# The depthwise convolution as banded matmuls per channel, LayerNorm along the free axis, and queries padded to 128 rows

### What is the reference?

```python
DEPTH, D_MODEL, W_ = 2, 1024, 512          # x: (8, 4096, 1024)
def conv_module(a, conv_w, conv_b, ln_g, ln_b):      # 31 taps, one filter per channel
    ga, gb = jnp.split(a, 2, axis=-1)
    h = ga * jax.nn.sigmoid(gb)
    h = lax.conv_general_dilated(h, conv_w[:, None, :], window_strides=(1,), padding=[(15, 15)],
        dimension_numbers=('NWC', 'WIO', 'NWC'), feature_group_count=512) + conv_b
    return jax.nn.silu(layer_norm(h, ln_g, ln_b))     # LayerNorm over the 512 channels

def hybrid_layer(x, ...):
    h = rms_norm(x, norm_g)
    z = h @ w_in                                      # (T, 1024) @ (1024, 10240)
    a_val, qkv, c_in, d_in, br_gates, merge_logits = jnp.split(z, IN_SPLITS, axis=-1)
    y_a = fourier_mixer(a_val)
    y_b = neighborhood_attention(q, k, v, rpb)        # 8 heads of 64, windows of 8 x 16 on a 64 x 64 grid
    y_c = conv_module(c_in, conv_w, conv_b, conv_ln_g, conv_ln_b)
    y_d = spatial_gating(d_in, sgu_ln_g, sgu_ln_b, sgu_w, sgu_b)
    ys = jnp.stack([y_a, y_b, y_c, y_d], axis=2) * jax.nn.silu(br_gates)
    proj = jnp.einsum('btnw,nwd->btnd', ys, w_branch)
    merged = jnp.sum(jax.nn.sigmoid(merge_logits) * proj, axis=2)
    return x + merged @ w_out
```

### What was edited?

The values of the convolution (`gb`, `ga`) are now made with tokens on partitions and stored to `hc_d` as [token, channel]. 43 windows of 126 tokens (96 outputs and 30 of overlap) are loaded into one tile `X` [127 partitions, 43 windows, 512 channels]; row 127 holds the constant 2. The taps are expanded through DRAM into Toeplitz tiles `Tt`, 32 channels each (126 partitions x 4034 values, 16 loads for a layer), with the bias as the last row. For each of the 512 channels one matmul multiplies its band (128 columns, of which 96 are used) by the channel's 43 columns of `X`, read with a stride of 512 elements. The results, 10 or 11 channels in a PSUM bank, are copied over `X`. Mean and variance come from `bn_stats` along the free axis, the inverse root from GpSimd, and the normalization from ScalarE with a scale and a bias for each partition. Matmuls with a flipped identity then turn the tokens back onto the free axis, in 9 chunks of 480 tokens. The order of the groups changes: all gates 10 come right behind the convolution's values, then 8 of the 32 groups 11 (with the channel matmuls between 72 and 104), then 36 groups 9 mixed with 14 groups 11, then the rest; the attention begins 7 groups before the merge passes, counted to where its first loads are issued. The queries of each head are loaded into tiles whose other 64 rows are zero, and the scores use 128 rows.

```diff
+CW = 96
+CP = CW + 30
+NW = 43
+CT = 506
+TL = 32 * CP + 2
...
-        groups, start = [], []
-        for it in range(12):
-            start.append(len(groups))
-            if it < 8:
-                for g in range(4):
-                    groups += [(7, g, it), (8, g, it)]
+        groups = [(c, g, b) for b in range(8) for g in range(4) for c in (7, 8)]
+        groups += [(10, g, b) for b in range(8) for g in range(4)]
+        gates = [(11, g, b) for b in range(8) for g in range(4)]
+        groups += gates[:8]
+        c0 = len(groups)
+        for j in range(50):
+            if j * 18 // 25 == (j + 1) * 18 // 25:
+                groups.append(gates[8 + j - j * 18 // 25])
             else:
-                for b in (2 * (it - 8), 2 * (it - 8) + 1):
-                    groups += [(10, g, b) for g in range(4)]
-            if 3 <= it < 11:
-                groups += [(9, g, it - 3) for g in range(4)]
-        gb0 = len(groups)
+                groups.append((9, j * 18 // 25 % 4, j * 18 // 25 // 4))
+        groups += gates[22:]
...
         for b in range(8):
-            put(sides, start[b + 2], ("XC", l, b))
+            put(sides, 8 * b + 12, ("XW", l, b))
+        for i in range(3):
+            put(sides, 16 + 4 * i, ("TL", l, i))
+        for i in range(48):
+            j = 72 + (c0 - 72) * i // 48
+            put(sides, j, ("CM", l, i))
+            if i % 3 == 2 and i // 3 + 3 < 16:
+                put(sides, j, ("TL", l, i // 3 + 3))
...
-        ld = gb0 + 9
+        ld = c0 + 42 + 3 + 8 + 4
...
-        if kind in ("v", "n"):
+        if kind in ("v", "n", "gb", "ga"):
...
-    def pe_conv(e, l, b, g):
-        i = l * 32 + 4 * b + g
...
-        for m in range(8):
-            for q in range(4):
-                ins = e.matmul(bank(4 + g % 2)[q * 32:(q + 1) * 32, :], lhsT=Wc[:, 4 * g + q, m, :], rhs=X[b % 2][:, 4 * g + q, 4 * m:4 * m + 512],
-                               start=(m == 0), stop=(m == 7), tile_position=(0, q * 32))
+    def pe_conv(e, l, i):
+        if i == 0:
+            e.wait_ge(s_x, 16 * 9 * (l + 1))
+            e.wait_ge(s_mxd, 64 * (l + 1))
             fourier_over(e, l)
-        else:
-            e.wait_ge(s_cx, 2 * (i - 1))
+        if i % 3 == 0:
+            e.wait_ge(s_tl[i // 3 % 3], 32 * tile_count(l, i // 3))
+        if i >= 4:
+            evacuated(e, l, i - 4)
+        c, n = conv_batch(i)
+        for j in range(n):
+            o = (11 * (i % 3) + j) * CP
+            ins = e.matmul(bank(4 + i % 4)[:, j * NW:(j + 1) * NW], lhsT=Tt[i // 3 % 3][0:CP + 1, o:o + 128], rhs=X[0:CP + 1, :, c + j], start=True, stop=True)
         ins.then_inc(s_cm, 1)
 
-    def pe_conv_stats(e, l, b):
...
-        for g in range(4):
-            e.matmul(bank(6), lhsT=ones512, rhs=cx[b % 2][:, g * 512:(g + 1) * 512], start=(g == 0), stop=(g == 3))
-        for g in range(4):
-            ins = e.matmul(bank(7), lhsT=ones512, rhs=sq[:, g * 512:(g + 1) * 512], start=(g == 0), stop=(g == 3))
+    def pe_conv_transposes(e, l, b, g):
+        e.wait_ge(s_ap, l * NW + windows(b)[-1] + 1)
...
+        for i, n in enumerate(windows(b)):
+            w = min(CW, nt - CW * i)
+            ins = e.matmul(bank(4 + g)[:, CW * i:CW * i + w], lhsT=X[0:CW, n, g * 128:(g + 1) * 128], rhs=flip[0:CW, 0:w], start=True, stop=True)
...
         for h in range(2):
             e.matmul(bank(4 + h)[:, 0:nr * w].rearrange("p (r c) -> p r c", c=w),
-                     lhsT=qt[t % 3][64 * h:64 * h + 64, hp * 128:(hp + 1) * 128],
-                     rhs=kw[64 * h:64 * h + 64, hp, :, c0:c0 + w], start=True, stop=True).then_inc(s_Q, 1)
+                     lhsT=qt[t % 3][:, hp, h, :], rhs=kw[:, hp, :, c0:c0 + w], start=True, stop=True).then_inc(s_Q, 1)
...
+    def conv_copy(l, i):
+
+        c, n = conv_batch(i)
+        return X[0:CW, :, c:c + n], bank(4 + i % 4)[0:CW, 0:n * NW].rearrange("p (c n) -> p n c", n=NW)
+
+    def act_conv_copy(e, l, i):
+        e.wait_ge(s_cm, l * 48 + i + 1)
+        dst, src = conv_copy(l, i)
+        e.activation(out=dst, in_=src, func=AF.Copy, scale=0.5).then_inc(s_cea, 1)
+
+    def act_conv_norm(e, l, b, n):
+        e.wait_ge(s_rp, 4 * (l * 9 + b + 1))
+        e.activation(out=X[0:CW, n, :], in_=X[0:CW, n, :], func=AF.Identity, scale=crs[0:CW, n:n + 1], bias=cnm[0:CW, n:n + 1]).then_inc(s_ap, 1)
...
+    def dve_conv_copy(e, l, i):
+        e.wait_ge(s_cm, l * 48 + i + 1)
+        dst, src = conv_copy(l, i)
+        e.tensor_scalar(out=dst, in0=src, scalar1=0.5, scalar2=None, op0=ALU.mult).then_inc(s_ced, 1)
+
+    def dve_conv_stats(e, l, n):
...
+        e.bn_stats(out=cst[0:CW, k:k + 6], in_=X[0:CW, n, :]).then_inc(s_bs, 1)
+        e.wait_ge(s_bs, 2 * j + 1)
+        e.bn_aggr(out=cmv[0:CW, n, :], in_=cst[0:CW, k:k + 6]).then_inc(s_bs, 1)
...
+            elif k == "XW":
                 l, b = t[1], t[2]
...
+                stage_stored(e, SU[l, 8, b])
+                ns = [n for n in range(NW) if min(CW * n + CP - 16, T - 1) // 512 == b]
+                src = bass.AP(hc_d, (1 + CW * ns[0]) * W, [[W, CP], [CW * W, len(ns)], [1, W]])
+                e.dma_start(out=X[0:CP, ns[0]:ns[-1] + 1, :], in_=src).then_inc(s_x, 16)
+            elif k == "TL":
...
+                    e.wait_ge(s_cm, l * 48 + 3 * (i - 3) + 3)
+                o = 2 * l * 128 * CT + 32 * CP * i
+                e.dma_start(out=Tt[i % 3][0:CP, 0:TL], in_=bass.AP(tz_d, o, [[1, CP], [1, TL]])).then_inc(s_tl[i % 3], 16)
...
-                e.dma_start(out=qt[u % 3], in_=q_d.ap()[u]).then_inc(s_aq[u % 3], 16)
+                for h in range(2):
+                    e.dma_start(out=qt[u % 3][64 * h:64 * h + 64, :, h, :],
+                                in_=q_d.ap()[u][64 * h:64 * h + 64].rearrange("p (g x) -> p g x", g=4)).then_inc(s_aq[u % 3], 16)
```

### Where does the old version spend its time?

The page is one execution under the profiler, slowest core; times in us unless marked ns, Lnnn a source line. Parts: engine busy times, 40 slices in busy tenths (PEclk is TensorE's granted clock), DMA queues, the critical chain, the costliest instruction groups (busy, mean ns, idle before and its releaser), DMA issues.

```text
span 3490.6 us, 69480 instructions; the slowest of 8 cores (3472.1 to 3490.6 us)
## 1 busy us (share of the span) xinstructions
PE 3414.0 (98%) x21298; PEld 1676.9 (48%) x21298; DVE 1787.3 (51%) x3591; ACT 1572.4 (45%) x3003; POOL 228.4 (7%) x422
## 2 busy tenths in 40 slices
PE   6999999999999999999999999999999999999998
PEld 3455544444555555444444555444445555554443
DVE  3426753465555555445513277435645555554555
ACT  4523324564666666223330243255656666652222
POOL 1101110000000000001100011000000000000111
PEclk9999999999999999999999999999999999999999
DMA  7641055568775757745453201656595747666444
GB/s 177 188 99 37 31 110 115 126 139 189 189 172 155 184 149 168 200 133 165 139 145 97 66 31 43 130 108 138 130 209 163 190 147 175 158 154 187 145 163 151
DMA packets 313937, 488.29 MB, mean 140 GB/s; under 512 B 21264, under 2 KB 239600, under 8 KB 311280
## 3 DMA queue, kind: packets, MB, share of 16 engines
q1 hardware_dynamic: 228560, 416.61, 40.6%
q0 software_dynamic: 85024, 67.25, 14.1%
HBM read 416.77 MB, written 134.25 MB: 158 GB/s over the span
## 4 chain that ended last, share of the span: by engine, by line
PE 88%; DMA 5%; DVE 4%; issue 2%; ACT 1%; DVEq 0%; SPq 0%; POOL 0%; ACTq 0%; POOLq 0%
PE ps L815 19%; PE ps L837 15%; PE ps L826 10%; PE ps L829 6%; PE ps L1023 6%; PE ps L800 6%; PE ps L806 4%; PE ps L929 3%; PE ps L803 3%; PE ps L833 3%; PE ps L810 3%; PE ps L979 3%; DMA gb_d<-sb 2%; PE ps L960 2%; PE ps L999 1%
## 5 line engine op out<-in xcount | busy, mean ns | idle before, releaser
L1095 ACT ACTIVATE sb<-ps 128x512 bf16<-128x512 f32 x832 | 494.9, 597 | 1195.5 <-PE ps L815 525.6
L815 PE MATMUL ps<-sb 128*128 128x512 bf16 x3072 | 729.5, 380 | 0.0
L837 PE MATMUL ps<-sb 128*128 128x512 bf16 x3072 | 697.0, 379 | 2.2 <-ACT sb L1110 1.5
L837 PEld LDWEIGHTS ps<-sb 128*128 128x128 bf16 x3072 | 290.8, 98 | 345.7 <-issue 25.8
L815 PEld LDWEIGHTS ps<-sb 128*128 128x128 bf16 x3072 | 288.9, 98 | 339.3 <-issue 16.9
L826 PE MATMUL ps<-sb 128*128 128x512 bf16 x1536 | 397.7, 381 | 10.4 <-DMA sb<-ys_d 10.4
L1417 DVE CUSTOM_DVE_ANT_0 sb<-ps,sb 128x360 f32<-128x360 f32 (+5 forms) x512 | 270.7, 566 | 203.2 <-PE ps L960 202.9
L1197 ACT ACTIVATE sb<-sb 128x360 bf16<-128x360 f32 (+5 forms) x512 | 313.4, 616 | 2.7 <-DVE sb L1417 1.9
L1285 DVE SCALAR_TENSOR_TENSOR sb<-sb,ps 128x512 bf16<-128x512 bf16 x256 | 175.7, 686 | 152.5 <-PE ps L826 150.2
L829 PE MATMUL ps<-sb 128*128 128x512 bf16 x1024 | 241.9, 379 | 0.0
L800 PE MATMUL ps<-sb 128*128 128x512 bf16 x1024 | 234.6, 380 | 2.1 <-DMA sb<-w_in 2.1
(11 more groups left out here) (113 smaller groups left out, 3807.7 us busy)
## 6 DMA issues: line engine op xcount, KB each, us to landing
sb<-ys_d SPq DMA_DIRECT2D x208, 512.0 KB, 5.0
sb<-x SPq DMA_DIRECT2D x96, 512.0 KB, 4.7
sb<-hc_d SPq DMA_DIRECT2D x64, 540.0 KB, 9.1
ys_d<-sb SPq DMA_DIRECT2D x64, 512.0 KB, 3.3
sb<-w_in POOLq DMA_DIRECT2D x24, 1024.0 KB, 13.4
acc_d<-sb SPq DMA_DIRECT2D x64, 256.0 KB, 3.6
sb<-acc_d SPq DMA_DIRECT2D x16, 1024.0 KB, 7.1
x<-sb SPq DMA_DIRECT2D x32, 512.0 KB, 5.7
```

The source lines that it names most:

```text
L815: ins = e.matmul(out, lhsT=wl[:, k, p["d_"] * 128:(p["d_"] + 1) * 128], rhs=hT[:, k, cols], start=(k == 0), stop=(k == 7))
L837: ins = e.matmul(out, lhsT=w[:, k, g * 128:(g + 1) * 128], rhs=hT[:, k, cols], start=(k == 0), stop=(k == 7))
L1095: e.activation(out=th[p["th"]], in_=src, func=AF.Tanh, scale=0.5).then_inc(s_za, 1)
```

### How fast was the old version?

| | |
|---|---|
| time, median of 3 runs | 3499.33 us (3495.9 to 3563.56) |
| the profiled execution's own time | 3492.19 us |
| its span, slowest core | 3490.6 us (cores: 3472.1 to 3490.6) |
| mean granted TensorE clock | 0.996 to 0.998 on all cores |
| PE busy | 3414.0 us, 98% |
| DVE busy | 1787.3 us, 51% |
| ACT busy | 1572.4 us, 45% |
| chain that ended last | PE 88%, DMA 5%, DVE 4%, issue 2% |
| DMA | 488.29 MB, mean 140 GB/s |

### What did the forecast say?

The prediction took TensorE, busy 98% of the span, as the bound. TensorE's gain, score loss and new waits summed as -82 + 12 + 28 = -42 us, giving 3457 us, range 3412 to 3502 us.

### Did it help?

Slower: a run takes 2.1% more time than it did.

The kernel became slower: 3570.5 and 3573.2 us, against 3495.9 and 3499.3 us for the kernel before, a ratio of 1.0212 with a 95% interval of 1.0168 to 1.0256. The forecast was 3457 us, and its range ended at 3502 us.

The account below looks back on a forecast made before the run.

Parts of the forecast that it names:

- term for new waits: In the convolution stage: 14 us of waits for each layer, from band-tile loads and VectorE's work, 28 us in all.
- VectorE's work behind the convolution: Behind the band-tile loads, VectorE has statistics, gating and 50 groups' products in about 95 us.
- the band tiles as the danger to the queues: In each layer's convolution, loads and stores of about 20 MB need 80 us at some 250 GB/s, like the dense groups.
- 42 ns for each of 1024: In the convolution: 1024 added channel matmuls of 43 columns at 42 ns each, 43 us.
- the bad case: In the convolution: the channel matmuls at 72 ns each would take 74 us.
- 15 us instead of 21: Behind the normalization: 344 turning matmuls of 96 columns at 60 ns each make 21 us.
- TensorE's gain: On TensorE: removed convolution work less the added channel and turning matmuls, a gain of about 82 us.
- The padded scores: In the attention: score pairs one after the other lose about 12 us over 256 pairs, despite fewer row changes.
- The removed work: In the old convolution: 64 units of 1.84 us and 16 sets of sums, 118 + 28 = 146 us.
- what leaves TensorE leaves the end time: Whole kernel: TensorE, busy 98% of the span, passes its savings to the end time unless something new makes it wait.
- The way to a slower kernel that the forecast named: In the convolution: band tiles at half rate or channel matmuls above 100 ns, 50 us more per layer, ending near 3550 us.

### Why was the prediction wrong?

**The outcome and its main cause.** The forecast was 42 us faster; the kernel became about 74 us slower (ratio 1.0212). TensorE's work did shrink, but the new order of the program made TensorE stand. Its idle time grew from 76.6 to 188.7 us, and the 112.1 us are three waits: the matmuls that turn the normalized windows back waited 52.3 us for ScalarE, the merge passes' products of branch outputs 66.3 us instead of 10.4, most of it for loads, and the channel matmuls 7.7 us instead of 3.8. Four edits that change only the order, and leave out no work (the attention's first loads spread out, the turning matmuls later, the normalizations later, the second pass's weights later), brought the time from about 3572 us to between 3467.7 and 3487.9 us, 0.995 of the kernel before (0.993 to 0.997). The order, not the work, made the kernel slower. The step of the forecast that failed is its term for new waits: it put them at 28 us in all, for late band tiles and for VectorE's work, and 112.1 us came, in places that it did not look at. It also had no term for the lower clock that came with them.

**Of what the order cost, two thirds lay in the convolution.** From the Fourier transform's first matmul to the first of the merge passes, the two layers took 576.0 and 582.5 us as changed, 561.5 and 565.0 with the turning matmuls three groups later, and 546.0 and 549.3 with the normalizations two groups later as well; before the change it was 571.2 and 571.8. The order of that stage alone cost 63.2 us; the same edits took 30.2 us out of the merge passes. With only the attention's loads spread, the stage stayed at 577.2 and 582.5 us. The forecast had looked at the amount of VectorE's work behind the convolution, in about 95 us, and had asked whether it fits. It did fit: with better order TensorE idled 4.4 of 80 us instead of 15.7, and VectorE and ScalarE both did more in those 80 us. What failed was the chain of statistics, inverse roots, normalization and turning, that crosses four engines which each work in order. With too few groups between its links each engine waits for the slowest and holds the dense groups' tanh and products behind it.

**The lower clock made the waits dearer.** Between 740 and 820 us TensorE idled 17.6 of 80 us and the granted clock averaged 0.91, between its two levels of 1.2 and 2.4 GHz; a dense group behind a wait of 3 us took 2.84 us instead of 1.78. In the stretch that holds the convolution, the same matmuls kept TensorE busy for 1089.1 us as changed and for 1067.1 us with the four edits, so the lower clock cost about 22 us there. With the turning matmuls alone moved, the clock between 740 and 820 us was 1.00 and the kernel 36 us faster; on one core, where the span fell by 33 us, 20 of them were waits and 13 the clock. The forecast had no term for this.

**The burst of loads.** The forecast named the band tiles as the danger to the queues, 20 MB in about 80 us for each layer. They did no harm: the queues moved 237 GB/s between 620 and 700 us, near the 250 of the forecast, and the channel matmuls waited 1.7 us for the tiles in all. It passed over what the diff also moved, the attention's first loads, from 23 groups ahead of the merge passes to 3 (where the description of the change says 7). Its first loads had run under gates that need nothing from the queues; now they held SyncE's queue from 846 to 873 us, with the last gate's store and the passes' own loads behind them, and TensorE stood for 25.6 us in one piece. Spread one by one over the start of the passes, the loads let the time fall by 21 us, to 3550.4 us, and the products' waits from 66.3 to 26.8 us. That edit also starts the attention's own matmuls some 9 us later, and no run separates the two.

**What stays open.** With all four edits the stretch from the first to the last merge-logit start is 653.5 and 644.3 us on the slowest core, against 632.7 and 633.0 before, 32.1 us more for both layers. TensorE idles there for 37.5 us instead of 10.7. Of that the products wait 20.4 us for loads and 5.2 us for VectorE, and about 6 us of the rest of the difference are attention matmuls that the kernel before ran ahead of this stretch. Over the eight cores the products' waits for loads average 9.7 us, against 3.1 us before the change. The DMA share was 1.07 between 840 and 900 us, and 1.00 in the kernel before, which suggests full queues; that is not shown. The smaller rows of the padded query loads are not the reason: with the scores and their loads as before the change the waits were 19.4 us on the slowest core and 9.5 us on average. The attention's first loads, which now run beside those of the passes, and the weights of the second pass, 2.25 MB, remain. With the weights 40 groups later and the normalizations two groups later the average fell from 17.3 to 9.7 us, and no run separated the two.

**The channel matmul was mis-sized.** The forecast took 42 ns for each of 1024, from small matmuls with contiguous columns, and 74 us in all as the bad case. They took 75 ns, 77 us in all. With 43 contiguous columns instead, the same matmul started every 25 ns; with a stride of 32 or of 512 elements it took 74 ns, whatever the weights' offset or width. So the stride costs 1024 x 49 ns = 50 us. The Trainium skill, page "Advanced Engine Details and Errata", section "SBUF Cachelines", says that successive accesses to a different line of 16 bytes each pay a penalty. This trace agrees: strides of 64 bytes and of 1 KB, which both reach another line with each element, cost the same, three times as much as contiguous columns; a shorter stride was not run. The turning matmuls took 43 ns (10 from 741.45 to 741.88 us), 15 us instead of 21. With these numbers TensorE's gain was 146 - 77 - 15 = 54 us, not 82. With the four edits TensorE is in fact busy for 57.2 us less in the stretch that holds the convolution, about 6 us of which are attention matmuls that moved out of it. This error of 28 us is real, but with everything else as forecast it would only have turned 42 us faster into 14; it does not make a slower kernel.

**The padded scores cost nothing that the runs can tell.** The forecast charged 12 us. The kernel with four edits took 3476.6 and 3477.6 us without padding, inside the 3467.7 to 3487.9 us with it. A pair of 480 columns takes 0.41 us one after the other, 0.31 us side by side, but the change from 128 to 64 rows added 0.10 us to the transposes ahead of it. The Trainium skill, page "TensorEngine Tiling (Array Packing)", section "Key Properties", says that changing the tiling mode drains TensorE; the 0.10 us agree with that.

**What held.** The removed work was rightly read from the starts, 1.84 us for a unit of the old convolution and 1.73 us for a set of sums, and it was rightly said that what leaves TensorE leaves the end time unless something makes it wait. The way to a slower kernel that the forecast named, late band tiles or channel matmuls above 100 ns, was not the one that came.

### What carries over to other kernels?

Where TensorE is busy 98% of the time, a change that moves work is first a change of order: list for each new link between engines how many dense groups stand between its two ends, and what else each in-order queue has in front of it. Look at every load that the diff moves, however small its part in the description, and at what TensorE does meanwhile that needs no load. If a kernel has become slower although TensorE works less, compare idle time by waiter before doubting the idea; here four edits of the order returned about 96 us. And read such waits on every core: the products' waits were 20.4 us on the slowest core of the kernel with these edits and 1.8 us on another.

### What did the runs show of the hardware?

- A matmul of 43 moving columns started every 25 ns with contiguous bf16 columns and every 74 ns with a stride of 32 or 512 elements. 96 weight columns instead of 128, and weights at offsets of 128 instead of 126 elements, changed nothing.
- In the stage with waits of about 3 us, one every 14 us, the granted clock averaged 0.91, and the single wait of 25.6 us took the next matmuls to half speed (1.87 us for four that take 1.03).
- Two matmuls of 64 rows side by side in the upper and lower half save 0.10 us on a pair of 480 columns, and the change from 128 rows costs 0.10 us ahead of them.
- Issuing takes time of its own: 8 loads of the attention's values took SyncE 8.60 us to issue at the start of the merge passes, 6.15 us in the kernel before, where a lone load of 512 KB takes 0.33 us. A store of 512 KB issued into that burst needed 18.1 us to land; the page's median for stores of that size to `ys_d` is 3.8 us.
